# A hybrid SSD and attention backbone on one core: the last scan group gated by token parts, and two matmul ends and their norms split by token halves

## The edit

In the last scan group the tiles 12 to 15 of G (gated by zp) are gated in three token parts, as soon as a chunk of the scan is final, and squared in wide tiles that reuse x; the parts of chunks 2 and 3 are summed by TensorE directly. The reload of x moves behind the root. The last pair of W_out and the last quarter of the first down projection are computed for the context tokens first and then for the latent tokens, and the norm behind each is made in two halves; the first pair of FFN units and the first two V units also go by token halves. ScalarE now does the modulation of these norms. The modulation units (ada) shift between loops.

```diff
+            def h_part(n, h, between):                      # ScalarE
+                t0, t1 = HALF[h]
+                at = HN[n] * KC
+                for k in range(KC):
+                    act.wait_ge(nt_ok, at + k + 1)
+                    if k >= 2:
+                        act.wait_ge(h_ok, at + k - 1)
+                    act.activation(n32[:, k % 2, t0:t1], nt[:, k % 2, t0:t1], ACT.Identity, scale=wsc[:, k, h:h + 1],
+                                   bias=wsh[:, k, h:h + 1]).then_inc(n32_ok, 1)
+                    act.wait_ge(n32_ok, at + k + 1)
+                    act.activation(hh[:, k, t0:t1], n32[:, k % 2, t0:t1], ACT.Copy).then_inc(hh_ok, 1)
+                    if k in between:
+                        cvt_half(*between[k])
+            def halves(ns, squares, up, k0, nxt):           # ScalarE
+                u0, u1 = Unit(nxt), Unit(nxt + 1)
+                square_pair(squares, k0, 0, up, TC)
+                cvt_half(u0, 0, 0, UF // 2)
+                root(ns[0], D, 0, 2)
+                h_part(ns[0], 0, {1: (u0, 1, UF // 2, UF), 5: (u1, 0, 0, UF // 2)})
+                cvt_half(u1, 1, UF // 2, UF)
+                square_pair(squares + 2, k0, TC, up + 2)
+                root(ns[1], D, 2)
+                h_part(ns[1], 1, {})
...
-                for q in range(4):                          # ScalarE, last scan group
-                    exps(g, 3, q)
+                exps(g, 3, 0)
+                exps(g, 3, 1)
                 act.wait_ge(gl_ok, 4)
-                z_out(u.plus(2))
+                square_z(4)
+                act.wait_ge(gz_ok, 1)
+                act.activation(sqA, G[:, 12:16, 0:TC], ACT.Square).then_inc(sqd, 4)
+                exps(g, 3, 2)
+                exps(g, 3, 3)
+                act.wait_ge(gz_ok, 2)
+                act.activation(sqB, G[:, 12:16, TC:TC + P], ACT.Square).then_inc(gsq, 1)
                 act.wait_ge(crow_in, 16)
                 act.activation(araw[:, :], araw[:, :], ACT.Silu).then_inc(srow_ok, 1)
+                z_out(u.plus(2))
+                act.wait_ge(gz_ok, 3)
+                act.activation(sqC, G[:, 12:16, TC + P:T], ACT.Square).then_inc(gsq, 1)
+                act.wait_ge(gl_ok, 6)
+                square_z(7)
                 sqrt_ahead()
-                square_z(4)
                 cvt_half(u.plus(4), 0, 0, UF // 2)
                 cvt_half(u.plus(4), 1, UF // 2, UF)
-                act.wait_ge(gl_ok, 6)
-                square_z(5)
-                act.wait_ge(gl_ok, 8)
-                square_z(6)
-                act.wait_ge(gl_ok, 10)
-                square_z(7)
-                act.dma_start(x[:, :, :], xT).then_inc(in_x_again, 16)
...
+                    gate_part(1, 0, TC)                     # VectorE, last scan group
                     gate(1)
                     add_z(2)
                 half_chunk(g, 2, 1)
                 from_state(g, 2)
+                if not more:
+                    add_z(3)
                 from_chunk(g, 2)
                 if not more:
+                    gate_part(2, TC, TC + P)
                     cvt(u.plus(3))
                 half_chunk(g, 3, 0)
+                if not more:
+                    add_z(4)
                 off(g, 3)
+                    add_part()
                 half_chunk(g, 3, 1)
                 from_state(g, 3)
-                    add_z(3)
                 from_chunk(g, 3)
...
+            gate_part(3, TC + P, T)                         # VectorE, after the scan
             gate(2)
-            gate(3)
-            gate(4)
-            add_z(4)
-            add_z(5)
+            add_z(7)
             cvt_half(Unit(U_OUT + 1), 0, 0, UF // 2)
-            add_z(6)
-            add_z(7)
             inverse(1, 0)
...
+            def halves(ns, squares, part, nxt):             # VectorE
+                u0, u1 = Unit(nxt), Unit(nxt + 1)
+                ve.wait_ge(ctx_mm, part + 1)
+                residual(6, GB[2:4], 0, TC)
+                sums(squares, 0, TC)
+                inverse(ns[0], 0, 2)
+                cvt_half(u0, 0, 0, UF // 2)
+                h_part(ns[0], 0, {1: (u0, 1, UF // 2, UF), 5: (u1, 0, 0, UF // 2)})
+                ve.wait_ge(unit_done, u0.half + UD)
+                residual(6, (YB, AB), TC)
+                cvt_half(u1, 1, UF // 2, UF)
+                sums(squares + 2, TC)
+                inverse(ns[1], 2)
+                h_part(ns[1], 1, {})
...
+            for hf in range(2):                             # TensorE, last pair of W_out
+                gemm(Unit(U_OUT + 6 + hf), ctx_banks, (gh, gl), range(8 * hf, 8 * hf + 8), 0, 15, t1=TC, early=ctx_mm)
+            for hf in range(2):
+                gemm(Unit(U_OUT + 6 + hf), lat_banks, (gh, gl), range(8 * hf, 8 * hf + 8), 0, 15, t0=TC,
+                     hooks=({5: lambda: half_sum(N2[0], SQ_X[2] + 6, 0)}, {0: lambda: half_bcast(N2[0], 0)})[hf])
...
+                    for h, (a, e) in enumerate(HALF):       # TensorE, first pair of FFN units
+                        for s in range(2):
+                            gemm(Unit(ugu + s), [(j, GB[2 * s + j][:, a:e]) for j in range(2)], H, range(KC), 0, KC - 1, t0=a, t1=e,
+                                 ready=(h_ok, h0 + h * KC) if s == 0 else None, quiet=not h,
+                                 hooks={4: lambda: half_sum(N2[1], SQ_X[2] + 6, 1), 7: lambda: half_bcast(N2[1], 1)} if (h, s) == (0, 1) else None)
...
-            norm(3, 0, SQ_X[4])                             # TensorE, last quarter of the down projection, then V
+            gemm(Unit(U_DN0 + 9), ctx_banks, (ah, al), range(0, 8), 0, FC - 1, t1=TC, also=both)
+            for k in (1, 2):
+                gemm(Unit(U_DN0 + 9 + k), ctx_banks, (ah, al), range(*DNK[k]), 0, FC - 1, t1=TC, early=ctx_mm)
+            for k in (1, 2):
+                gemm(Unit(U_DN0 + 9 + k), lat_banks, (ah, al), range(*DNK[k]), 0, FC - 1, t0=TC,
+                     hooks=({4: lambda: half_sum(N3[0], SQ_X[3] + 6, 0)}, {0: lambda: half_bcast(N3[0], 0)})[k - 1])
...
+            v_mm(Unit(U_V), (0, 1), 0, False)
+            v_mm(Unit(U_V + 1), (0, 1), None, False, {4: lambda: half_sum(N3[1], SQ_X[3] + 6, 1), 7: lambda: half_bcast(N3[1], 1)})
+            v_mm(Unit(U_V), (2, 3), 1)
+            v_mm(Unit(U_V + 1), (2, 3))
```

More of the change, by code:

```diff
@@ L91 @@
 ADA_OUT = 4
-ADA_GU = FC
+ADA_GU = FC - 2
 class Unit:
@@ L700, in _ @@
                 act.activation(gh[:, k, :], nt[:, k % 2, :], ACT.Copy).then_inc(gn_h, 1)
[L702 to L708, removed]
+            for n in range(3):
+                for k in range(2, 4):
+                    cvt_half(Unit(U_OUT + 2 * n + k), 0, 0, UF // 2)
+                    cvt_half(Unit(U_OUT + 2 * n + k), 1, UF // 2, UF)
+                square_pair(SQ_X[2] + 2 * n, 2 * n, 0, 2 * n)
             def ffn(layer, ugu, udn, t0, with_ada):
@@ L726, in ffn @@
                 sqrt_ahead()
-                for m in range(4):
+                for m in range(4 if layer else 3):
                     for k in range(3):
@@ L733, in ffn @@
                             cvt_on(nxt, UF if 3 * m + k + 1 == 12 else (b - a) * UN)
-                    square_pair(SQ_X[3 + 2 * layer] + 2 * m, 2 * m, t0, 8 + 16 * layer + 2 * m)
-            root(2, D, 0)
-            h_hi(2, 0)
+                    square_pair(SQ_X[3 + 2 * layer] + 2 * m, 2 * m, t0, XU[3 + 2 * layer] + 2 * m)
+            halves(N2, SQ_X[2] + 6, XU[2] + 6, 6, U_GU0)
             ffn(0, U_GU0, U_DN0, 0, True)
-            root(3, D, 0)
-            h_hi(3, 0)
+            cvt_on(Unit(U_DN0 + 10), 7 * UN)
+            cvt_half(Unit(U_DN0 + 11), 1, UF // 2, 7 * UN)
+            halves(N3, SQ_X[3] + 6, XU[3] + 6, 6, U_V)
             act.wait_ge(lam, 2)
             act.activation(ls, ls, ACT.Exp).then_inc(lam, 1)
-            with act.Fori(0, 2) as i:
-                cvt_on(Unit(U_V + 1, 2, i))
-                cvt_on(Unit(U_V + 2, 2, i))
+            for i in range(2):
+                if i == 0:
+                    cvt_half(Unit(U_V + 2), 0, 0, UF // 2)
+                else:
+                    cvt_on(Unit(U_V + 3))
+                cvt_on(Unit(U_V + 2 + 2 * i))
                 act.wait_ge(unit_done, i * 4 + (2 * U_V + UD + 4))
@@ L827, in _ @@
                     cvt_on(Unit(U_WO + m + 1, 2, i))
-                    square_pair(i * 4 + (SQ_X[4] + 2 * m), i * 4 + 2 * m, TC, i * 4 + (16 + 2 * m))
+                    square_pair(i * 4 + (SQ_X[4] + 2 * m), i * 4 + 2 * m, TC, i * 4 + (XU[4] + 2 * m))
             cvt_half(Unit(U_GU1 + 1), 1, UF // 2, UF)
-            root(4, D, 2)
-            h_hi(4, TC)
+            root(N4, D, 2)
+            h_hi(N4, TC)
             ffn(1, U_GU1, U_DN1, TC, False)
-            root(5, D, 2)
+            root(N5, D, 2)
         @block.vector
@@ L894, in gates, with inverse, add_square, h_part @@
                 step(ve.tensor_scalar(gcol[:, :, :], adac[:, l, at:at + KC, :], 1.0 / scale, None, ALU.mult))
-            def inverse(n, cs):
+            def inverse(n, cs, ce=4):
```

(201 more changed lines are left out.)

50 lines of the change are left out of this document (30 added, 20 removed).

## The computation

```python
for i in range(DEPTH):                       # DEPTH = 2, layer 1 needs no context output
    a_lat = modulate(rmsnorm(x_lat, norm1_w[i]), sh1, sc1)
    a_ctx = modulate(rmsnorm(x_ctx, norm1_w[i]), csh1, csc1)
    m_lat, m_ctx = ssd_mixer(...) if i == 0 else diff_attn(...)
    x_lat = x_lat + g1 * m_lat
    x_lat = x_lat + g2 * swiglu(modulate(rmsnorm(x_lat, norm2_w[i]), sh2, sc2), ...)
    if need_ctx:                             # the same for x_ctx
        ...
return rmsnorm(x_lat, final_norm_w)

def finish(y, xs, z, ref):                   # the end of the SSD mixer
    y = y + xs * d_skip[:, None]
    y = rmsnorm(y * silu(z), gnorm_w)        # over 2048 channels
    return y @ w_out

def swiglu(h, w_gate, w_up, w_down):
    return (silu(h @ w_gate) * (h @ w_up)) @ w_down
```

## Baseline

| | before |
|---|---|
| time, median of 3 | 1300.51 us |
| time of the profiled execution | 1301.61 us |
| its span | 1299.9 us |
| mean granted TensorE clock | 0.958 |
| TensorE matmul busy | 1172.0 us (90%) |
| VectorE busy | 895.7 us (69%) |
| ScalarE busy | 589.2 us (45%) |
| chain that ended last | PE 77%, DVE 13%, ACT 4%, issue 4% |

### Its profile

How to read it: one execution, slowest core, us unless ns; L and a number is a source line. 1 busy time by engine, 2 the same in 40 slices (tenths; PEclk the granted TensorE clock), 3 DMA queues, 4 the chain that set the end, 5 groups by cost and what they waited for, 6 DMA issues and landing times.

```text
span 1299.9 us, 20157 instructions
## 1 busy us (share of the span) xinstructions
PE 1172.0 (90%) x7132; PEld 671.7 (52%) x7132; DVE 895.7 (69%) x1395; ACT 589.2 (45%) x1028; POOL 90.0 (7%) x102
## 2 busy tenths in 40 slices
PE   4999899898984997899999999988999968899997
PEld 2545454444442443344444444446755537688886
DVE  5695968769667976987888776736266657765564
ACT  5664754647564422333334322224245534566642
POOL 0004031140500000000000000000000000000000
PEclk9999999999997999999999999998999968899998
DMA  9332131220414154255555454221321103355552
GB/s 388 140 103 93 66 129 43 86 97 32 150 45 163 59 204 156 105 195 217 194 194 214 172 209 189 89 98 66 120 74 65 65 1 114 128 208 199 199 196 90
DMA packets 24526, 173.93 MB, mean 134 GB/s; under 512 B 2720, under 2 KB 2720, under 8 KB 5536
## 3 DMA queue, kind: packets, MB, share of 16 engines
q1 hardware_dynamic: 18432, 128.24, 26.9%
q0 software_dynamic: 4608, 33.56, 7.2%
q10 hardware_dynamic: 1440, 11.53, 2.5%
HBM read 172.27 MB, written 1.05 MB: 133 GB/s over the span
## 4 chain that ended last, share of the span: by engine, by line
PE 77%; DVE 13%; ACT 4%; issue 4%; DVEq 0%; DMA 0%; ACTq 0%; POOL 0%; SPq 0%; POOLq 0%
PE bank L1496 21%; PE bank L1498 20%; PE bank L1497 20%; PE bank L1669 2%; DVE arena L1010 1%; PE bank L1851 1%; DVE wl L849 1%; PE bank L1865 1%; DVE arena L926 1%; DVE arena L921 1%; PE bank L1698 1%; PE bank L1838 1%; ACT wh L408 1%; PE bank L1840 1%; PE bank L1839 1%
## 5 line engine op out<-in xcount | busy, mean ns | idle before, releaser
L849 DVE SCALAR_TENSOR_TENSOR wl<-raw,wh 128x1024 f16<-128x1024 f32 x224 | 267.6, 1210 | 209.4 <-ACT wh L408 207.4
L1496 PE MATMUL bank<-hh,wh 128*128 128x512 f16 (+1 forms) x1136 | 388.8, 342 | 18.6 <-DVE hl L917 8.1
L1497 PE MATMUL bank<-hl,wh 128*128 128x512 f16 (+1 forms) x1136 | 388.0, 342 | 0.0
L1498 PE MATMUL bank<-hh,wl 128*128 128x512 f16 (+1 forms) x1136 | 388.0, 342 | 0.0
L408 ACT ACTIVATE wh<-raw 128x1024 f16<-128x1024 f32 x224 | 229.3, 1043 | 296.3 <-PE bank L1498 231.6
L1496 PE MATMUL bank<-arena,wh 128*128 128x512 f16 (+1 forms) x544 | 182.4, 335 | 7.2 <-DVE arena L1270 2.8
L1497 PE MATMUL bank<-arena,wh 128*128 128x512 f16 (+1 forms) x544 | 182.4, 335 | 0.0
L1498 PE MATMUL bank<-arena,wl 128*128 128x512 f16 (+1 forms) x544 | 182.3, 335 | 0.0
L1496 PEld LDWEIGHTS bank<-hh,wh 128*128 128x128 f16 x1136 | 111.7, 98 | 122.0 <-issue 38.3
L1498 PEld LDWEIGHTS bank<-hh,wl 128*128 128x128 f16 x1136 | 111.6, 98 | 90.8 <-issue 1.4
L1497 PEld LDWEIGHTS bank<-hl,wh 128*128 128x128 f16 x1136 | 111.6, 98 | 80.0 <-issue 6.5
(11 more groups left out here) (228 smaller groups left out, 1345.8 us busy)
## 6 DMA issues: line engine op xcount, KB each, us to landing
raw<-wgu SPq DMA_DIRECT2D x44, 1024.0 KB, 4.8
arena<-wadaT POOLq DMA_DIRECT2D x32, 1024.0 KB, 5.1
raw<-wdn SPq DMA_DIRECT2D x16, 896.0 KB, 4.6
raw<-wxg SPq DMA_DIRECT2D x12, 1024.0 KB, 4.9
arena<-wada SPq DMA_DIRECT2D x8, 1024.0 KB, 19.1
raw<-wz SPq DMA_DIRECT2D x8, 1024.0 KB, 4.8
araw<-wada ACTq DMA_DIRECT2D x8, 1024.0 KB, 4.8
raw<-wout SPq DMA_DIRECT2D x8, 1024.0 KB, 4.8
```

Of the source, the lines that this page charges most:

```text
L849: ve.scalar_tensor_tensor(wl[:, u.slot, a:b], raw[:, u.slot, a:b], WS, wh[:, u.slot, a:b], ALU.mult, ALU.subtract).then_inc(lo_done, 1)
L1496: pe.matmul(o, wh[:, u.slot, wsl], ahi[:, k, t0:t1], start=st, stop=False)
L1497: pe.matmul(o, wh[:, u.slot, wsl], alo[:, k, t0:t1], start=False, stop=False)
L1498: i = pe.matmul(o, wl[:, u.slot, wsl], ahi[:, k, t0:t1], start=False, stop=en)
```

## A guess before measuring

TensorE was taken as the limit, idle or slow-clocked at three norms behind serial VectorE and ScalarE chains. Gains of 8 (scan's end), 6.5 (W_out to FFN) and 6.5 (down projection to V) sum to 21 us: 1279.5 us, range 1270 to 1291.

## Timing with the edit

The kernel now needs 1.1% less time.

| | before | after |
|---|---|---|
| time, median of 4 | 1300.38 us (1299.88 to 1303.63) | 1288.61 us (1284.88 to 1289.62) |
| ratio, 95% interval | | 0.9893 (0.9877 to 0.9908) |
| profiled execution, its span | 1301.61, 1299.9 us | 1287.75, 1286.0 us |
| mean granted TensorE clock | 0.958 | 0.968 |

What follows compares the result with a forecast made beforehand.

Steps and rivals of the forecast that it cites:

- After the scan, 12.5 us estimated in place of 22.8 between its last matmul and W_out: Scan's end: keeping one quarter-token gate, one pair of gates and one of squares cuts TensorE's 22.8 us gap to 12.5.
- The scan's end 2.5 us later through extra work on VectorE and ScalarE: During the scan: added VectorE and ScalarE work pushes its end back about 2.5 us, leaving a net gain of about 8.
- 14.4 us lost between W_out and the FFN before: Old kernel, W_out's end at 509.33 to first FFN unit's end near 534.5: its 48 matmuls need 10.5 us, 14.4 lost.
- Two sums and broadcasts for 3 us: Split norm between W_out and FFN: two sums and broadcasts on TensorE remain, 3 us of the 8 us still lost.
- A wait for the first latent chunk and a pace of 1 us a chunk, 5 us: Latent half before the FFN: waiting for the first tile and about 1 us a chunk against 0.65 cost 5 us.
- The context norm hides behind the latent matmuls of W_out: Between W_out and FFN: the context half of the norm is hidden by 10 us of latent matmuls, no loss counted.
- The down projection's end of the same shape, another 6.5 us: Between first down projection and V: same shape and a like stall as after W_out, so another 6.5 us gained.
- Halved matmuls cost nothing: Token-half matmuls at the splits: same columns in all; weight loads double but stay hidden.
- Weight units held until the latent half delay the next units' conversions: Slower case, about 1308 us: this delay plus scan stalls cost more than the hidden norms give; chance of slower 0.03.

## Afterwards

### Why the prediction was right in its direction and too large in size

The time fell because TensorE's idle stretches behind three norms were filled: the median went from 1300.38 to 1288.61 us, ratio 0.9893 (0.9877 to 0.9908), and the scan's end alone (0.9936) and the two splits by token halves alone (0.9937) each bring about 8 us. What mainly kept it from the forecast 1279.5 us is a term of the splits that was put at nothing: the context half of each norm did not hide behind the matmuls ahead of it, above all because weight conversions (the high part on ScalarE, the low part on VectorE) stand between its chunks. With these conversions cut from 1024 to 64 columns the kernel took 1278.16 us (0.9820); with all of them kept and VectorE's part moved two chunks later, 1281.66 us (0.9844).

- **After the scan, 12.5 us estimated in place of 22.8 between its last matmul and W_out: right.** It measured 12.6 us.
- **The scan's end 2.5 us later through extra work on VectorE and ScalarE: nearly right in size, but in part by another cause.** It measured 4.7 us in the trace, of which 1.4 lie in the start-up, so 3.2. About 1.6 us are VectorE's extra work; about 1.3 us come from TensorE's matmuls at the lower clock (0.50 from 398.00 to 401.20 us, 1.00 there before), which followed a wait of 2.08 us. Net 7.1 us against the forecast 8.
- **14.4 us lost between W_out and the FFN before: a chunk too little.** The estimate let the first FFN unit end near 534.5, with one chunk of six matmuls left at 533.17 us; there were two, and the unit ends at 535.8. From the end of W_out (509.55) to the third FFN unit (546.13) it is 36.6 us for two units of 10.35, 15.9 lost.
- **Two sums and broadcasts for 3 us: smaller.** In the kernel after each sum takes 0.50 us and each broadcast 0.60, 2.2 us in all. TensorE comes to them at full clock, and each has half the tokens; before, the one broadcast of 512 columns took 2.1 us at the lower clock.
- **A wait for the first latent chunk and a pace of 1 us a chunk, 5 us: nearly right.** The wait is 2.15 us, and the latent part of the first unit takes 7.25 us for 5.2 us of matmuls: 4.2 us. The pace is 0.94 us a chunk, set by ScalarE with 0.59 us for the modulation and 0.42 for the high part, which overlap a little. The Trainium skill, "ScalarE: Activation LUTs", section "What ACT_TABLE_LOAD costs", gives 186 ns plus 0.833 ns a column and about 93 ns more for each per-partition pointer operand. By that 256 columns are an estimated 399 ns plain and 585 ns with a scale and a bias column; the trace's 0.42 and 0.59 us agree.
- **The context norm hides behind the latent matmuls of W_out: this step failed.** It was priced at nothing. When these matmuls end, at 504.07, only the first of its eight chunks (128 channels each, the context tokens) is finished; the last is ready at 513.60. The broadcast comes only 5 us before the end of W_out, and eight chunks at 0.94 us do not fit, but the larger part is the weight conversions: each stops ScalarE's chunks for 2.67 us, twice at each split, because VectorE waits for ScalarE's high part and ScalarE then waits for the chunk queued behind VectorE's low part. The context part of the first FFN unit took 10.2 us in place of 5.2: 5.0 us for a term put at nothing. With the conversions cut to 64 columns, the stretch from the first context matmul to the second broadcast fell from 15.84 to 12.24 us, and at V from 17.88 to 12.90.
- **The down projection's end of the same shape, another 6.5 us: the shape was right, the size was not.** The context part of the first V unit took 11.6 us (859.36 to 870.97) for 5.4 us of matmuls at 0.112 us each, with the same two conversions between its chunks, and the stretch from the third FFN unit to the end of the down projection became about 1 us longer with a sum, a broadcast and halved matmuls in it. The stretch up to the third V unit gave 3.0 us, the one up to the third FFN unit 5.3.
- **Halved matmuls cost nothing: right.** They step at 0.109 us, two of them 0.218 against 0.2155 for one of 512 columns. The Trainium skill, "TensorE: Matmul & The Clock Gate", section "Wait — 56ns, not 53.3ns?", has a fixed 2.5 ns per matmul at full clock; the trace agrees, and over the 344 matmuls more that the profile's page counts (7476 against 7132) this makes an estimated 0.9 us.
- **Weight units held until the latent half delay the next units' conversions: did not happen.** The third FFN unit follows at 535.14 without a wait, and the third V unit after 0.86 us (0.87 before).

The forecast 21 us became 7.1 + 5.3 + 3.0 = 15.4 in the stretches that the change touches; the start-up took 1.4 back in the profiled execution, and the medians of the two kernels lie 2.1 us closer together than their profiled executions.

### What to carry to other kernels

Where two engines hand chunks to each other, work put between two chunks in both programs at the same place is paid twice, once on each engine, while the other waits; give the second engine its part one or two chunks later, or put it where neither is in the chain. Here that alone, with the same instructions, took the kernel from 0.9893 to 0.9844 of the time before. And when a chain is to hide behind matmuls, count from where its first input is ready, with everything else in the two programs on the way, and not only the length of the matmuls.

### What the runs showed of the hardware

In the kernel after, TensorE's clock fell to the lower level (0.50 of 2.4 GHz) in the first split, after waits of which none was longer than 2.45 us: five in the context half, the longest of 2.45 us, then one of 2.15 us before the latent half. TensorE was already at work again when it fell (stretches of the kernel after):

```profile
520.00:522.60 2.60, 0.51 (x3) 0.11 (x1) 1.27 (x4) 1.53 (x4) 0.00 (x0) 1.00 0.00 0
522.60:524.40 1.80, 1.67 (x12) 1.02 (x12) 1.43 (x5) 1.77 (x4) 0.00 (x0) 0.94 0.00 0
524.40:527.60 3.20, 3.15 (x15) 2.26 (x16) 2.59 (x7) 3.07 (x9) 0.00 (x0) 0.50 0.00 0
527.60:530.00 2.40, 2.40 (x24) 2.15 (x22) 1.24 (x3) 1.95 (x4) 0.00 (x0) 1.00 0.00 0
```

With the conversions cut to 64 columns the same wait of 2.15 us came before the latent half, but none in the context half was longer than 0.38 us, and the clock stayed at 1.00 through the stretch. The fall cost almost nothing there: without it the two latent parts took 12.40 us (518.07 to 530.47) against 12.49 (522.65 to 535.14), as the first of them is paced by the chunks (7.25 us for 5.2 us of matmuls).

```profile
503.00:527.00 24.00, 20.26 (x170) 15.55 (x168) 14.65 (x35) 16.59 (x34) 0.00 (x0) 1.00 0.23 84
```

That row is the stretch of the kernel with the conversions cut. The start-up, which no kernel here changes, moved the same matmul between 50.6 and 52.6 us over the six profiled executions, and the stretch behind the third V unit, unchanged as well, took between 390.6 and 392.6 us; so a difference of a microsecond or two between two traces has to be read between points that enclose the change.
